# A two-block transformer kernel: conditioning sums folded to 64 lanes before they are transposed

**Profiler page.** One profiled execution on the slowest core, in us unless ns is written; L12 is line 12 of the kernel. 1 busy time (PEld: TensorE's weight loads), 2 busy tenths in 40 slices (PEclk: granted clock), 3 DMA queues, 4 the chain that ended last, 5 costly groups with the idle time before them and its releaser, 6 DMA issues.

```text
span 2837.0 us, 33955 instructions
## 1 busy us (share of the span) xinstructions
PE 2818.5 (99%) x13151; PEld 2333.5 (82%) x13151; DVE 2005.0 (71%) x2614; ACT 1365.0 (48%) x1733; POOL 23.5 (1%) x47
## 2 busy tenths in 40 slices
PE   9999999999999999999999999999999999999999
PEld 7888888888888888788888788888878888888887
DVE  6876799999877668756647888877765655655444
ACT  6655544444443447632334666654454444444333
POOL 2000000000000000000000000000000000000000
PEclk9999999999999999999999999999999999999999
DMA  7545687887878778456646544457767777776564
GB/s 258 151 134 178 186 258 251 255 257 248 259 248 271 268 256 264 147 160 189 178 145 187 151 120 126 119 188 260 232 191 228 223 223 226 225 228 201 191 192 153
DMA packets 299952, 583.18 MB, mean 206 GB/s; under 512 B 18394, under 2 KB 18802, under 8 KB 299153
## 3 DMA queue, kind: packets, MB, share of 16 engines
q1 hardware_dynamic: 296896, 572.01, 64.6%
q0 software_dynamic: 2320, 7.96, 0.9%
q10 hardware_dynamic: 576, 1.05, 0.1%
HBM read 578.85 MB, written 2.10 MB: 205 GB/s over the span
## 4 chain that ended last, share of the span: by engine, by line
PE 94%; DVE 3%; ACT 1%; issue 1%; DMA 1%; SPq 0%; ACTq 0%; DVEq 0%
PE psum L566 22%; PE psum L563 22%; PE psum L565 22%; PE psum L636 3%; PE psum L638 3%; PE psum L637 3%; PE psum L3099 2%; PE psum L3101 2%; PE psum L3100 2%; PE psum L511 1%; PE psum L513 1%; PE psum L512 1%; PE psum L3119 1%; PE psum L591 1%; PE psum L3159 1%
## 5 line engine op out<-in xcount | busy, mean ns | idle before, releaser
L719 DVE TENSOR_TENSOR w_lo<-w_raw,w_hi 128x1024 fp32r<-128x1024 f32 x776 | 945.7, 1223 | 607.8 <-ACT w_hi L713 603.9
L713 ACT ACTIVATE w_hi<-w_raw 128x1024 fp32r<-128x1024 f32 x776 | 821.9, 1060 | 1085.1 <-PE psum L566 1015.7
L563 PE MATMUL psum<-w_hi,x_split 128*128 128x512 f32 x1880 | 737.3, 392 | 0.0
L566 PE MATMUL psum<-w_hi,x_split 128*128 128x512 f32 x1880 | 732.3, 390 | 0.0
L565 PE MATMUL psum<-w_lo,x_split 128*128 128x512 f32 x1880 | 731.8, 389 | 0.0
L566 PEld LDWEIGHTS psum<-w_hi,x_split 128*128 128x128 f32 x1880 | 352.9, 188 | 73.7
L563 PEld LDWEIGHTS psum<-w_hi,x_split 128*128 128x128 f32 x1880 | 353.1, 188 | 71.6 <-DVE x_split L2597 0.3
L565 PEld LDWEIGHTS psum<-w_lo,x_split 128*128 128x128 f32 x1880 | 353.2, 188 | 71.5
L563 PE MATMUL psum<-w_hi,hidden_split 128*128 128x512 f32 x704 | 274.9, 390 | 0.0
L566 PE MATMUL psum<-w_hi,hidden_split 128*128 128x512 f32 x704 | 274.0, 389 | 0.0
L565 PE MATMUL psum<-w_lo,hidden_split 128*128 128x512 f32 x704 | 273.9, 389 | 0.0
(11 more groups left out here) (405 smaller groups left out, 3619.1 us busy)
## 6 DMA issues: line engine op xcount, KB each, us to landing
w_raw<-in_w_in SPq DMA_DIRECT2D x216, 512.0 KB, 3.6
w_raw<-in_w_ada SPq DMA_DIRECT2D x192, 512.0 KB, 4.8
w_raw<-in_w_ffn_up SPq DMA_DIRECT2D x176, 512.0 KB, 4.5
w_raw<-in_w_ffn_down SPq DMA_DIRECT2D x88, 512.0 KB, 5.5
w_raw<-in_w_ff_gate SPq DMA_DIRECT2D x88, 512.0 KB, 4.2
w_raw<-in_w_ff_up SPq DMA_DIRECT2D x88, 512.0 KB, 4.2
w_raw<-in_w_ff_down SPq DMA_DIRECT2D x88, 512.0 KB, 4.7
w_raw<-in_w_out SPq DMA_DIRECT2D x64, 512.0 KB, 4.7
```

What stands on the lines that cost most here:

```text
L563: nc.tensor.matmul(to, x_hi[:, tokens], hi, start=u == 0 and t == 0, stop=False, skip_group_check=True)
L566: mm = nc.tensor.matmul(to, x_lo[:, tokens], hi, start=False, stop=end and t == 1, skip_group_check=True)
L713: nc.scalar.activation(w_hi[:, b.slot(n)], raw[:, b.raw_slot(k)], ACT.Copy).then_inc(w_rounded, 1)
L719: nc.vector.tensor_tensor(w_lo[:, slot], raw[:, b.raw_slot(k)], r(w_hi[:, slot]), ALU.subtract).then_inc(w_split, 1)
```

**Old kernel.**

- median of 3 runs: 2840.43 us (2838.44 to 2840.92)
- the profiled execution: 2838.6 us, of which its span is 2837.0 us
- busy share of the span: PE 99%, weight loads 82%, DVE 71%, ACT 48%, POOL 1%
- instructions: 33955, of which PE 13151 matmuls and as many weight loads
- DMA: 583.18 MB, mean 206 GB/s

**Computes.**

```python
def adaln(cond, w_ada, b_ada):
    return jnp.split(jax.nn.silu(cond) @ w_ada + b_ada, ADA_CHUNKS, axis=-1)   # 6 chunks of 2048
...
m_lat = [m[:, None, :] for m in adaln(c, w_ada[l], b_ada[l])]
m_ctx = adaln(c_ctx, w_ada[l], b_ada[l])
hc = modulate(rms_norm(ctx, norm1_g[l]), m_ctx[0], m_ctx[1])
h = modulate(rms_norm(x, norm1_g[l]), m_lat[0], m_lat[1])
...
x_new = x + m_lat[2] * merge_branches(oa, ob, ga, gb, w_br_a[l], w_br_b[l], w_out[l])
x_new = swiglu_sublayer(x_new, m_lat[3], m_lat[4], m_lat[5], norm2_g[l], ...)
```

**Change tried.** The running sum of 128 lanes by 512 columns is folded to 128 lanes by 256: `FOLD` (a new buffer of 128x256; the first 256 columns of `TAB` for the second vector) gets in its lower 64 lanes the upper 64 lanes' first 256 columns, and in its upper 64 lanes the lower lanes' last 256 columns, by two ACT copies (`ada_shift`, at the end of ACT's iteration `done + 1`), and DVE adds the other halves in place by two additions (`ada_fold`, after the low part in DVE's iteration `done + 2`). PE then transposes two pieces, after unit `done + 5`, and DVE reduces 64 columns for each result, in iteration `done + 6`. A new group's first sum waits for the fold of the group that held the buffer, no longer for its transposes. The conditions that counted `at + 3` count `at + 5`, and one late step of out2 moves by one unit.

```diff
--- before.py
+++ after.py
@@ -310,6 +310,7 @@
         ROWS = freed("row_split", [P, 512], F32R)
         QH = freed("q_hi", [P, 2, L], F32R)
         ST = sb("stat", [P, 512])
+        FOLD = sb("fold", [P, 256])
         PS = ctx.enter_context(nc.psum_tensor("psum", [P, 8, 512], F32))
 
         def const(name):
@@ -392,6 +393,8 @@
         BACK_Q = PS[:, 6:8, :].rearrange("p b (h n) -> p (b h) n", h=2)
 
         ADA_SUM = ST[:, 0:GC], SM[:, 96:96 + GC]
+
+        ADA_FOLD = FOLD, TAB[:, 0:256]
 
         def ada_sum(b, i, v):
             return TOK[:, 1] if b.ada_cols[i] in (9, 11) else ADA_SUM[v]
@@ -466,13 +469,13 @@
         def ada_turn(pe, b, n):
 
             for i, at in enumerate(b.done):
-                if n == at + 3:
-                    pe.wait_ge(w_split, b.load(b.last_part[i]) + RAW + 1)
+                if n == at + 5:
+                    pe.wait_ge(S("ada_folded"), b.ada_group(i) + 1)
                     pe.wait_ge(ada_evacuated, b.ada_group(i) + 1)
                     for v in range(b.conditions(i)):
-                        for f in range(NF):
-                            ins = nc.tensor.transpose(PS[:, 6 + v, f * P:f * P + P],
-                                                      ada_sum(b, i, v)[:, f * P:f * P + P], const("ident"))
+                        for h in range(2):
+                            ins = nc.tensor.transpose(PS[:, 6 + v, h * P:h * P + P],
+                                                      ADA_FOLD[v][:, h * P:h * P + P], const("ident"))
                     ins.then_inc(ada_turned, 1)
 
         def stream_in(pe, ready, late):
@@ -661,7 +664,7 @@
                     pe.wait_ge(pre_ready, pre_count("norm1", n + 1))
                 pe.wait_ge(w_split, b.load(b.at[n]) + RAW + 1)
                 chunks(n, kv_order(j) if u == 7 else range(4))
-                if n - 3 in b.done:
+                if n - 5 in b.done:
                     turned = sum(n > 8 * g + 13 for g in K_GROUPS)
                     if turned:
                         pe.wait_ge(S("head_out"), 4 * turned)
@@ -684,6 +687,7 @@
                                          ACT.Copy).then_inc(w_rounded, 1)
                 if not evac_first and u == b.Us[j] - 1:
                     evac(b, j, n)
+                ada_shift(act, b, n)
                 if late is not None:
                     late(b, j, u)
 
@@ -736,8 +741,9 @@
             dve.wait_ge(w_landed[slot], b.landed(k))
             for t in range(2):
                 if u == 0 and t == 0:
+                    assert len(folded) >= b.ada_freed(i)
                     if b.ada_freed(i) > 0:
-                        dve.wait_ge(ada_turned, b.ada_freed(i))
+                        dve.wait_ge(S("ada_folded"), b.ada_freed(i))
                 elif t == 0:
                     dve.wait_ge(w_split, b.load(prev_ada[name][k]) + RAW + 1)
                 else:
@@ -750,14 +756,42 @@
                         ins = nc.vector.scalar_tensor_tensor(total, raw[:, slot, t], c, total, ALU.mult, ALU.add)
                 ins.then_inc(ada_half if t == 0 else w_split, 1)
 
+        folded = []
+
+        def ada_shift(act, b, n):
+
+            for i, at in enumerate(b.done):
+                if n == at + 1:
+                    act.wait_ge(w_split, b.load(b.last_part[i]) + RAW + 1)
+                    if b.ada_group(i) > 0:
+                        act.wait_ge(ada_turned, b.ada_group(i))
+                    for v in range(b.conditions(i)):
+                        total = ada_sum(b, i, v)
+                        nc.scalar.activation(ADA_FOLD[v][0:64], total[64:P, 0:256], ACT.Copy)
+                        ins = nc.scalar.activation(ADA_FOLD[v][64:P], total[0:64, 256:512], ACT.Copy)
+                    ins.then_inc(S("ada_shifted"), 1)
+
+        def ada_fold(dve, b, n):
+
+            for i, at in enumerate(b.done):
+                if n == at + 2:
+                    dve.wait_ge(S("ada_shifted"), b.ada_group(i) + 1)
+                    for v in range(b.conditions(i)):
+                        total, to = ada_sum(b, i, v), ADA_FOLD[v]
+                        nc.vector.tensor_tensor(to[0:64], to[0:64], total[0:64, 0:256], ALU.add)
+                        ins = nc.vector.tensor_tensor(to[64:P], to[64:P], total[64:P, 256:512], ALU.add)
+                    ins.then_inc(S("ada_folded"), 1)
+                    folded.append(i)
+
         def ada_evac(dve, b, n):
 
             for i, at in enumerate(b.done):
-                if n == at + 4:
+                if n == at + 6:
                     dve.wait_ge(ada_turned, b.ada_group(i) + 1)
                     for v in range(b.conditions(i)):
-                        ins = nc.vector.tensor_reduce(MADA[:, b.ada_cols[i] * NF:(b.ada_cols[i] + 1) * NF, v],
-                                                      PS[:, 6 + v, :].rearrange("p (f n) -> p f n", f=NF),
+                        to = MADA[:, b.ada_cols[i] * NF:(b.ada_cols[i] + 1) * NF, v]
+                        ins = nc.vector.tensor_reduce(to.rearrange("p (s h) -> p h s", h=2),
+                                                      PS[:, 6 + v, 0:2 * P].rearrange("p (h s l) -> p h s l", h=2, s=2),
                                                       AX.X, ALU.add)
                     ins.then_inc(ada_evacuated, 1)
 
@@ -774,6 +808,7 @@
                     dve.wait_ge(w_rounded, b.unit(n) + RING + 1)
                     nc.vector.tensor_tensor(w_lo[:, slot], raw[:, b.raw_slot(k)], r(w_hi[:, slot]),
                                             ALU.subtract).then_inc(w_split, 1)
+                ada_fold(dve, b, n)
                 if n + RING < len(b.units):
                     for k, i, au in b.after[n + RING]:
                         ada_unit(dve, b, name, k, i, au)
@@ -2719,7 +2755,7 @@
             def out2_late(j, u):
                 if (j, u) == (0, 2):
                     merged_lo(3)
-                if (j, u) == (3, 2):
+                if (j, u) == (3, 3):
                     ada_done(dve, "out2")
                     ada_bias(3 * KT, 5 * KT, 0)
                     ch.wait()
@@ -3046,7 +3082,7 @@
                     i = K_GROUPS.index(j - 1)
                     pe.wait_ge(S("head_roped"), i + 1)
                     kv = PHASES["kv"]
-                    pe.wait_ge(ada_evacuated, 1 + kv.ada0 + sum(at + 3 <= 8 * j + u for at in kv.done))
+                    pe.wait_ge(ada_evacuated, 1 + kv.ada0 + sum(at + 5 <= 8 * j + u for at in kv.done))
                     if i > 0:
                         pe.wait_ge(S("head_out"), 4 * i)
                     for f in range(4):
@@ -3154,7 +3190,7 @@
                 if rd >= 1:
                     pe.wait_ge(S("pt_ready"), rd)
                 done = gate_units(min(rd, GATE_SLOTS) - 1).stop
-                pe.wait_ge(ada_evacuated, 1 + PHASES["gates"].ada0 + sum(at + 3 < done for at in PHASES["gates"].done))
+                pe.wait_ge(ada_evacuated, 1 + PHASES["gates"].ada0 + sum(at + 5 < done for at in PHASES["gates"].done))
                 for c in range(4):
                     ins = nc.tensor.transpose(PS[:, 6, c * P:c * P + P],
                                               PR[:, JOBS[rd][0] % 4, c * P:c * P + P], ident)
@@ -3163,7 +3199,7 @@
                     values(rd // 2 - 1)
                 for n in gate_units(rd):
                     gate_unit(n)
-                    if n - 3 in PHASES["gates"].done:
+                    if n - 5 in PHASES["gates"].done:
                         pe.wait_ge(S("pt_ready"), rd + 1)
                     ada_turn(pe, PHASES["gates"], n)
```

**Forecast.** PE, busy 99% of a 2837.0 us span, was taken as the bound. 7.0 us off for transposes and 8.8 on for two stalls gave +1.8, set against the runs' median of 2840.43: 2842.2 us, range 2838 to 2848.

**After the run.** Change in run time: +0.22%.

| | before | changed |
|---|---|---|
| median | 2840.43 us (11 runs) | 2846.68 us (11 runs, 2844.19 to 2848.16) |
| ratio to before | | 1.0022, 95% interval 1.0015 to 1.003 |
| profiled execution, span | 2838.6, 2837.0 | 2846.68, 2845.1 |
| mean granted clock of the profiled run | 1.0 | 0.997 |

The changed kernel is 6.2 us slower, just over the 0.2% under which the prediction speaks of no change. The range (2838 to 2848) holds it; the single figure, 2842.2, is 4.5 us short, and it is the rival with the falling clock that came about.

The account below looks back on a forecast made before the run.

Parts of the forecast that it names:

- the rival with the falling clock: PE falls to half clock in the K-turn stalls: one fall 2844.0 to 2845.8 us, two 2845.8 to 2849.4; chance 0.29.
- likeliest case: Two K-turn stalls with the clock staying up, less PE's saving: 2842.2 us, chance 0.52.
- PE's saving, 7.0 us: On PE, 64 of 128 transposes of conditioning sums go, at 0.109 us each: 7.0 us off.
- The fold beside PE, at 0: ACT's copies, DVE's additions and PE's wait for the additions, taken to fit in the slack: 0 us.
- about 4 us of cover: Up phase, second two-condition group: delayed low parts still come about 4 us before PE's matmuls need them.
- The two stalls, 4.4 us each: In the kv phase PE's K turns at units 29 and 37 wait for DVE's moved reduction: 8.8 us on.
- rival (a): The clock falls in the K-turn stalls, 1.8 to 3.6 us lost per fall; chance 0.29.
- the "Against" of (a): The one fall in the old trace came after about the same time, some 4 us, so a stall may end first.
- The sum: Whole kernel: -7.0 + 8.8 = +1.8 us, between +1.2 and +3.0, giving 2842.2 us.

Follow-up runs that it names:

- The two kernels with the fold and without the pauses: The changed kernel with the reduction in iteration done + 5: 2832.9 us; the changed kernel with the K turn after step u = 6: 2833.48 us.
- the transposes at four units: The changed kernel with its transposes four units behind the last sum and the reduction five: 2843.6 us, ratio 1.0015.
- the filled wait: The changed kernel with five idle matmuls before PE's wait at the K turns of units 29 and 37: 2842.76 us, ratio 1.0009.
- pauses of 2.85 us: The changed kernel with DVE's reduction put ahead of the two conditioning sums in its kv-phase iteration: 2841.88 us, ratio 1.0009.

**Why the prediction was right in its range and wrong in its likeliest case.**

- **PE's saving, 7.0 us:** right within 1 us. The two kernels with the fold and without the pauses are 6.7 and 6.2 us faster than before.
- **The fold beside PE, at 0:** right for the change as it stands: of the 7.0 us saved, 6.7 and 6.2 arrive in the two kernels without pauses, which leaves at most 0.8 us for it. The two rows that bounded it (0.42 for ACT, DVE and the reduction) were met within 0.01. But the cover was less than the text made it: "about 4 us of cover" was worked out for the low parts at one group; for the additions the cover is gone one unit earlier, as the transposes at four units show, because ACT's wait also delays another instruction of ACT for which DVE waits. The place that the prediction read did not have that; a later group has.
- **The two stalls, 4.4 us each:** right. The turns start 4.45 us later than 0.23 after the last matmul, by the chain that was named.
- **The clock:** here the likeliest case failed. The prediction gave 0.52 to a clock that stays up and 0.29 to rival (a), one or two falls, priced at 1.8 to 3.6 us each. The clock fell at both turns in the profiled run, and the filled wait prices both together at 3.2 to 3.9 us; by the windows the first lost 2.6 us and the second 1.7. So two falls cost about what the lower price gave (3.6). The term that was missing in the sum is this one, put at 0 in the likeliest case. The step that failed is the "Against" of (a): that the fall at the end of the trace came some 4 us after the last matmul was taken as the time that a pause must last, from one case. In the changed kernel it came after 2.6 us at the first turn, and pauses of 2.85 us have it too.
- **The sum:** 2833.2 (mean of the two kernels without pauses) + 8.8 (the two turns start 4.4 us late each) is 2842.0; the filled kernel has 2842.8, so 0.8 us are left over, within the spread of its runs (2840.1 to 2844.3). Another 3.9, of which 3.2 stay when each kernel is taken against its own before, gives the change, 2846.7.

The Trainium skill's rule that was cited ("TensorE: Matmul & The Clock Gate", "HAM oscillation — how this bites in real kernels") would have added one or two slow restarts; the trace agrees, with two.

The version that beats both kernels is the change with the reduction in iteration `done + 5`: 2832.9 us, 0.9977 of before.

**What to carry to other kernels.**

When a producer is moved later by a fixed number of steps, list every reader of what it makes and ask of each in which iteration it stands; a reader that stays in place can come to wait for the iteration whose start depends on the reader's own engine, and then waits for nearly all of that iteration (4.3 us here). A pause of the bounding engine costs its length and then the slow matmuls behind it: price both (pauses of 2.85 and 4.29 us had it here). Idle matmuls of the same length in the wait separate the two.

**What was not expected of the hardware.**

- The clock also falls where PE is busy. In the changed kernel's trace it falls at 1880.6, shortly after 32 matmuls of one column each, with PE busy throughout (timeline of PE, then windows before and in the fall); in the trace of before it stays up around the same 32:

```profile
1876.49 3.63 PE L3210 MATMUL psum<-constants,region_b 128*128 128x1 f32 x32
...
1875.00:1880.60 5.60, 5.60 (x43) 5.23 (x42) 4.73 (x5) 3.04 (x4) 0.00 (x0) 1.00 0.52 154
1880.70:1884.00 3.30, 3.30 (x9) 2.51 (x9) 0.00 (x0) 0.00 (x0) 0.00 (x0) 0.50 0.76 247
```

```profile
1868.60 3.63 PE L3174 MATMUL psum<-constants,region_b 128*128 128x1 f32 x32
...
1866.00:1872.00 6.00, 6.00 (x45) 5.53 (x43) 4.13 (x5) 4.16 (x5) 0.00 (x0) 1.00 0.55 172
```

  The same happens near 235 us, after 16 such matmuls and a pause of 0.25 us. Of the ten traces six have the fall near 235 and nine the one near 1880 (1867 to 1915); only that of before has neither. But a trace is one run. The mean clock over all runs of the kernel without pauses (the reduction one unit sooner) is 0.9987, and over before's runs beside it 0.9988; before's single runs lie between 0.998 and 1.000, with times from 2836.4 at 1.000 to 2845.7 at 0.998. So before's other runs lose as much clock as a changed kernel does away from the two turns, and these falls explain none of the change's loss. That they make much of the scatter is likely and not shown: where the clock fell in the runs without a trace is not on record, and no run was made to take the falls away.
- For the 16 transposes of a K turn PE needs 3.3 us at half clock where it needs 1.67 at full.
- Additions and copies on 64 lanes take as long as on 128 lanes of the same width (0.41 to 0.42 us).
